# A streamed two-layer encoder trunk: 16 ring slots with the low parts in place, constants made on chip, four weight loads at a time

**Trace summary.** The page is one execution under the profiler, slowest core; times in us unless marked ns, Lnnn a source line. Parts: engine busy times, 40 slices in busy tenths (PEclk is TensorE's granted clock), DMA queues, the critical chain, the costliest instruction groups (busy, mean ns, idle before and its releaser), DMA issues.

```text
span 363.1 us, 3611 instructions; the slowest of 8 cores (358.2 to 363.1 us)
## 1 busy us (share of the span) xinstructions
PE 325.1 (90%) x1443; PEld 189.2 (52%) x1443; DVE 160.7 (44%) x164; ACT 142.6 (39%) x142; POOL 34.0 (9%) x45
## 2 busy tenths in 40 slices
PE   7696999988989899999999999999999978777764
PEld 7263377755764687777987765432233322221111
DVE  1325253994988589888988830131120000000002
ACT  3307465475565577777777341221022010102001
POOL 3422920151000000000000004000000000000000
PEclk9699998999999999999999999999988888888887
DMA  6999999999997999999999999999999999999970
GB/s 181 321 341 342 344 343 335 338 334 344 331 339 231 269 317 338 336 345 341 344 342 349 344 318 324 341 347 340 345 344 344 341 351 309 341 343 337 341 239 32
DMA packets 17240, 116.07 MB, mean 320 GB/s; under 512 B 2036, under 2 KB 2420, under 8 KB 4296
## 3 DMA queue, kind: packets, MB, share of 16 engines
q1 hardware_dynamic: 16576, 114.30, 93.7%
q10 hardware_dynamic: 520, 1.51, 1.5%
q0 software_dynamic: 128, 0.03, 0.1%
HBM read 115.57 MB, written 0.26 MB: 319 GB/s over the span
## 4 chain that ended last, share of the span: by engine, by line
PE 59%; DMA 24%; DVE 10%; issue 2%; ACT 2%; SPq 1%; POOL 1%; DVEq 0%; ACTq 0%
DMA ring<-stream 24%; PE psum L611 17%; PE psum L577 11%; PE psum L578 10%; PE psum L579 10%; DVE w_lo L1089 6%; PE psum L568 3%; PE psum L558 3%; ACT w_hi L332 2%; PE psum L669 1%; PE psum L672 1%; POOL probs L1052 1%; SPq L308 1%; PE psum L716 1%; PE psum L804 1%
## 5 line engine op out<-in xcount | busy, mean ns | idle before, releaser
L1089 DVE TENSOR_TENSOR w_lo<-ring,w_hi 128x2048 fp32r<-128x2048 f32 x48 | 109.8, 2296 | 40.1 <-PE psum L579 30.9
L332 ACT ACTIVATE w_hi<-ring 128x2048 fp32r<-128x2048 f32 x48 | 91.5, 1915 | 37.9 <-PE psum L579 33.2
L611 PE MATMUL psum<-ring,nT 128*64 128x512 f32 (+2 forms) x288 | 68.6, 617 | 7.1 <-DMA ring<-stream 6.9
L577 PE MATMUL psum<-w_hi,n_lo 128*128 128x512 f32 (+1 forms) x124 | 49.1, 396 | 4.9 <-DVE w_lo L1089 3.1
L578 PE MATMUL psum<-w_lo,n_hi 128*128 128x512 f32 (+1 forms) x124 | 47.8, 385 | 0.0
L579 PE MATMUL psum<-w_hi,n_hi 128*128 128x512 f32 (+1 forms) x124 | 47.6, 384 | 0.0
L611 PEld LDWEIGHTS psum<-ring,nT 128*64 128x64 f32 x288 | 21.3, 148 | 47.2 <-issue 45.6
L611 PE MATMUL psum<-ring,hT 128*64 128x512 f32 x88 | 25.4, 710 | 8.4 <-DMA ring<-stream 8.3
L577 PEld LDWEIGHTS psum<-w_hi,n_lo 128*128 128x128 f32 x124 | 23.6, 191 | 13.4 <-issue 5.8
L1261 DVE SCALAR_TENSOR_TENSOR gate<-psum,rstd,gate 128x512 f32<-128x512 f32 (+2 forms) x9 | 6.3, 703 | 53.4 <-PE psum L611 53.4
L600 PE MATMUL psum<-ring,nT 128*128 128x512 f32 (+1 forms) x56 | 23.9, 582 | 3.7 <-DMA ring<-stream 3.7
(11 more groups left out here) (185 smaller groups left out, 329.7 us busy)
## 6 DMA issues: line engine op xcount, KB each, us to landing
ring<-stream SPq DMA_DIRECT2D x101, 1024.0 KB, 15.1
ring<-stream SPq DMA_DIRECT2D x8, 768.0 KB, 28.5
ring<-stream SPq DMA_DIRECT2D x2, 512.0 KB, 32.3
con<-consts ACTq DMA_DIRECT2D x1, 608.0 KB, 15.4
x<-x_main SPq DMA_DIRECT2D x1, 512.0 KB, 6.2
poolw<-pool_w ACTq DMA_DIRECT2D x1, 512.0 KB, 20.0
xe<-x_extra ACTq DMA_DIRECT2D x1, 256.0 KB, 10.6
fgain<-final_gain SPq DMA_DIRECT2D x2, 128.0 KB, 27.3
```

The lines of the kernel that those rows point to most:

```text
L332: return nc.scalar.activation(dst, src, ACT.Copy, scale=scale)
L577: nc.tensor.matmul(out, lhs_lo[:, k, :], hi, start=start, stop=False)
L611: mm = nc.tensor.matmul(psum[h * HALF:(h + 1) * HALF, bank, 0:width], lhs(k), w[:, 2 * i + h, :], start=k == k_first, stop=k == k_last)
L1089: nc.vector.tensor_tensor(w_lo[:, j % LO_SLOTS, 0:WIDTHS[n]], ring[:, n % SLOTS, 0:WIDTHS[n]], w_hi[:, j % HI_SLOTS, 0:WIDTHS[n]].bitcast( ...
```

**Timings so far.**

| | before |
|---|---|
| time, median of 3 | 365.13 us (363.75 to 376.19) |
| span of the profiled execution | 363.1 us (cores 358.2 to 363.1) |
| TensorE busy | 325.1 us, 90% |
| VectorE busy | 160.7 us, 44% |
| ScalarE busy | 142.6 us, 39% |
| GpSimd busy | 34.0 us, 9% |
| moved by DMA | 116.07 MB, mean 320 GB/s |

**Reference program.**

```python
for l in range(2):                                   # D_MODEL 1024, D_FF 2816
    h = rmsnorm(x, norm_mix[l])
    proj = h @ w_in[l]                               # u 512, q 512, k 128, v 128
    a = multiscale_pool(u, pool_w[l], pool_scale[l]) @ w_branch_pool[l]   # windows 2, 4, 8, 16
    q, k = rope(q, pos), rope(k, pos)
    b = swa_sink_attention(q, k, v, sinks[l]) @ w_branch_attn[l]          # own and previous chunk
    gates = sigmoid(h @ w_gate[l] + b_gate[l])
    x = x + (g_a * a + g_b * b) @ w_out[l]
    h2 = rmsnorm(x, norm_ffn[l])
    x = x + (silu(h2 @ w_ffn_gate[l]) * (h2 @ w_ffn_up[l])) @ w_ffn_down[l]
return rmsnorm(x, norm_final)                        # all float32
```

**Patch.** The ring has 16 slots, each a tile of its own; the low part is written over the chunk it comes from, so that a slot is free only after its product. A load is issued only when the load four before it has landed. The identity and the pooling matrices are made on chip (memsets, `affine_select` on GpSimd), the masks become one column each, the rotation tables lose their repeats, and what is left of the constants (312 columns) comes with `x`. The final gain comes as two rows that TensorE spreads. The halo's pooling rows are computed in four quarters of the partitions, its keys and values in two halves. The residual is added in PSUM by TensorE, the last sum stands in two banks, the last weights come in two loads of half the columns, and the store goes from two queues.

```diff
-SLOTS = 12
-HI_SLOTS, LO_SLOTS = 3, 2
+SLOTS = 16
+HI_SLOTS = 3
+FLIGHT = 4
@@ weight_chunks, layer 1
-            for t in (HT // 2 - 1, HT - 1):
-                add((l, "down", 0), "w_ffn_down", (t,), both)
+            add((l, "down", 0), "w_ffn_down", (HT // 2 - 1,), both)
+            for c in range(0, BANK, BANK // 2):
+                add((l, "down", 0), "w_ffn_down", (HT - 1,), [(c, BANK // 2), (BANK + c, BANK // 2)])
@@ tiles
-        ring = tile("ring", [P, SLOTS, SLOT])
+        ring_at = end[0]
+        ring = [tile(f"ring{i}", [P, SLOT]) for i in range(SLOTS)]
+        ring_lo = [tile(f"ring_lo{i}", [P, SLOT], F32R, at=ring_at + 4 * SLOT * i) for i in range(SLOTS)]
         w_hi = tile("w_hi", [P, HI_SLOTS, SLOT], F32R)
-        w_lo = tile("w_lo", [P, LO_SLOTS, SLOT], F32R)
@@ the queue of the weights
                 if n >= SLOTS:
-                    if n - SLOTS in SPLIT:
-                        sp.wait_ge(lo_ready, SPLIT.index(n - SLOTS) + 1)
-                    else:
-                        sp.wait_ge(products, n - SLOTS + 1)
+                    sp.wait_ge(products, n - SLOTS + 1)
+                if n >= FLIGHT:
+                    sp.wait_ge(landed[(n - FLIGHT) % SLOTS], 16 * ((n - FLIGHT) // SLOTS + 1))
...
-            for h in range(2):
-                sp.dma_start(fgain[h * HALF:(h + 1) * HALF], final_gain[h:h + 1].to_broadcast([HALF, BANK])
-                             ).then_inc(fgain_in, 16)
+                if n == 0:
+                    sp.dma_start(xe[:], x_extra).then_inc(xe_in, 16)
+                if n == 8:
+                    sp.dma_start(poolw[:], pool_w).then_inc(poolw_in, 16)
+                if n == DONE[0, "ffn_both", 5] + SLOTS - 1:
+                    for strip in range(4):
+                        sp.dma_start(bias[32 * strip:32 * strip + 1], gate_bias[strip:strip + 1, 1, :]
+                                     ).then_inc(rows_in, 16)
+                    for h in range(2):
+                        sp.dma_start(fgain[32 * h:32 * h + 1], final_gain[h:h + 1]).then_inc(rows_in, 16)
@@ ScalarE
-            act.dma_start(con[:, 0:C_FIRST], consts[:, 0:C_FIRST]).then_inc(first_in, 16)
-            act.dma_start(xe[:], x_extra).then_inc(xe_in, 16)
-            act.dma_start(con[:, C_FIRST:], consts[:, C_FIRST:]).then_inc(con_in, 16)
...
+                act.wait_ge(products, LAST + h + 1)
+                nc.scalar.activation(sq[:, half], psum[:, B_SUM[h], 0:BANK // 2], ACT.Square, accum_out=ss[:, h:h + 1]
+                                     ).then_inc(s["squared2"], 1)
+            act.wait_ge(s["folded"], 2)
+            nc.scalar.activation(ms[:], psum[:, B_FOLD, 0:1], ACT.Sqrt, bias=eps[:], scale=1.0 / D_MODEL
+                                 ).then_inc(s["rooted2"], 1)
@@ TensorE, the halo
-                        nc.tensor.matmul(psum[0:HALF, B_E, 0:2 * KV_WIDTH], eT[:, k, :], wkv[:, k, :],
-                                         start=k == 0, stop=k == KT - 1)
                         for h in range(2):
-                            mm = nc.tensor.matmul(psum[EXTRA[h], B_E, 0:POOL_WIDTH // 2], eT[:, k, HALF - QUARTER:HALF],
-                                                  wu[:, k % 4, h * POOL_WIDTH // 2:(h + 1) * POOL_WIDTH // 2],
-                                                  start=k == 0, stop=k == KT - 1)
+                            nc.tensor.matmul(psum[h * HALF:(h + 1) * HALF, B_E, 0:KV_WIDTH], eT[:, k, :],
+                                             wkv[:, k, h * KV_WIDTH:(h + 1) * KV_WIDTH], start=k == 0, stop=k == KT - 1)
+                        for g in range(N_GROUPS):
+                            mm = nc.tensor.matmul(psum[EXTRA[g], B_EXT, 0:P], eT[:, k, HALF - QUARTER:HALF],
+                                                  wu[:, k % 4, g * P:(g + 1) * P], start=k == 0, stop=k == KT - 1)
@@ TensorE, the last products
+                    for c, half in enumerate(HALVES):
+                        nc.tensor.matmul(psum[:, B_SUM[c], 0:BANK // 2], ident, xf[:, half], start=True, stop=False)
...
-                        folded(B_DOWN[0], hidden_half, w, (t, HT // 2 + t), 0, HT - 1, BANK).then_inc(products, 1)
+                        add_down(t, lambda h, c: w[:, h, HALVES[c]])
+                        add_down(HT // 2 + t, lambda h, c: w[:, 2 + h, HALVES[c]]).then_inc(products, 1)
...
-                    for t in (HT // 2 - 1, HT - 1):
-                        folded(B_DOWN[0], hidden_half, take(2, BANK), (t,), 0, HT - 1, BANK).then_inc(products, 1)
+                    w = take(2, BANK)
+                    add_down(HT // 2 - 1, lambda h, c: w[:, h, HALVES[c]]).then_inc(products, 1)
+                    for half in range(2):
+                        w = take(2, BANK // 2)
+                        add_down(HT - 1, lambda h, c: w[:, h, :], (half,)).then_inc(products, 1)
@@ new function of TensorE
+                    def add_down(k, tile_of, halves=(0, 1)):
+                        for c in halves:
+                            for h in range(2):
+                                mm = nc.tensor.matmul(psum[h * HALF:(h + 1) * HALF, B_SUM[c], 0:BANK // 2], hidden_half(k),
+                                                      tile_of(h, c), start=False, stop=k == HT - 1)
+                        return mm
@@ GpSimd, before its first rotation
+            nc.gpsimd.affine_select(ident[:], ones[:], [[-1, P]], ALU.is_equal, 0.0, base=0, channel_multiplier=1
+                                    ).then_inc(ident_ready, 1)
...
+                for g in range(N_GROUPS):
+                    reach = (2 << g) - 1
+                    band = pool_main[part, g, part]
+                    mm = nc.gpsimd.affine_select(band, band, [[-1, HALF]], ALU.is_ge, 0.0, base=reach,
+                                                 channel_multiplier=1)
...
+            for g in range(N_GROUPS):
+                mm = nc.gpsimd.tensor_tensor(pool_main[:, g, :], pool_main[:, g, :], ident, ALU.subtract)
+            mm.then_inc(band_ready, 1)
@@ VectorE
-                if j >= LO_SLOTS:
-                    dve.wait_ge(products, SPLIT[j - LO_SLOTS] + 1)
-                nc.vector.tensor_tensor(w_lo[:, j % LO_SLOTS, 0:WIDTHS[n]], ring[:, n % SLOTS, 0:WIDTHS[n]],
+                nc.vector.tensor_tensor(ring_lo[n % SLOTS][:, 0:WIDTHS[n]], ring[n % SLOTS][:, 0:WIDTHS[n]],
                                         w_hi[:, j % HI_SLOTS, 0:WIDTHS[n]].bitcast(F32), ALU.subtract
                                         ).then_inc(lo_ready, 1)
...
-            for half in HALVES:
-                nc.vector.tensor_tensor(xf[:, half], psum[:, B_DOWN[0], half], xf[:, half], ALU.add
-                                        ).then_inc(s["x_done"], 1)
...
-                row_sum(ss[:, h:h + 1], sq[:, half]).then_inc(s["summed2"], 1)
+                nc.vector.tensor_tensor(final[:, half], psum[:, B_SUM[h], 0:BANK // 2], fgain[:, half], ALU.mult
+                                        ).then_inc(weighted, 1)
```

More of the change, by code:

```diff
@@ L30 @@
 QUARTER = CHUNK // 2
-EXTRA = [slice(HALF + h * QUARTER, HALF + (h + 1) * QUARTER) for h in range(2)]
+EXTRA = [slice(g * QUARTER, (g + 1) * QUARTER) for g in range(N_GROUPS)]
 PAIRS = 4
@@ L55 @@
 C_PART = C_SINK + DEPTH * PAIRS
[L56 to L61, removed]
+C_MASK = C_PART + 4
+C_ROPE = C_MASK + 4
+C_COUNT = C_ROPE + 2 * TURN
+C_ALL = C_COUNT + N_GROUPS * REACH
 STRIPS0 = [(i * BANK, min(BANK, D_FF - i * BANK)) for i in range(-(-D_FF // BANK))]
@@ L136, with trunk @@
 DONE = {label: n + 1 for n, (label, _) in enumerate(CHUNKS)}
-PLAIN = [0, 1, 2, 3] + [n for n, (label, _) in enumerate(CHUNKS) if label in ((0, "ffn_gate", 0), (0, "ffn_up", 0))][0:2]
+LAST = len(CHUNKS) - 2
+PLAIN = [0, 1, 2, 3, 4] + [n for n, (label, _) in enumerate(CHUNKS) if label in ((0, "ffn_gate", 0), (0, "ffn_up", 0))][0:2]
 SPLIT = [n for n, (label, _) in enumerate(CHUNKS) if label[0] == 0 and n not in PLAIN]
-def trunk(nc, x_main, x_extra, stream, consts, pool_w, gate_bias, final_gain, out):
+def trunk(nc, x_main, x_extra, stream, pool_w, gate_bias, final_gain, out):
     ctx = ExitStack()
@@ L184, in trunk @@
         nT = tile("nT", [P, KT, P])
+        n_hi_at = end[0]
         n_hi = tile("n_hi", [P, KT, P], F32R)
@@ L187, in trunk @@
         n_lo = tile("n_lo", [P, KT, P], F32R)
+        gate_at = end[0]
         gate = tile("gate", [P, 4, BANK])
@@ L202, in trunk @@
         kvA = tile("kvA", [P, 2 * KV_WIDTH])
+        kT_at = end[0]
         kT = tile("kT", [P, 2, 2, P])
@@ L206, in trunk @@
         y_hi = tile("y_hi", [P, N_GROUPS, P], F32R)
+        y_lo_at = end[0]
         y_lo = tile("y_lo", [P, N_GROUPS, P], F32R)
@@ L211, in trunk @@
         probsT = tile("probsT", [P, 2, PAIRS, P])
[L212 to L219, removed]
-        assert end[0] <= nc.sbuf_usable_end
+        assert end[0] <= nc.sbuf_usable_end
+        mix_a = tile("mix_a", [P, BANK], at=probs_at)
+        mix_b = tile("mix_b", [P, BANK], at=probs_at + 4 * BANK)
```

(141 more changed lines are left out.)

186 lines of the change are left out of this document (97 added, 89 removed).

**After the run.** New time over old: 0.970, so faster.

| | before | changed |
|---|---|---|
| time, median of 4 | 364.44 us (362.68 to 376.19) | 357.0 us (352.47 to 359.71) |
| ratio to before, 95% interval | 1 | 0.970 (0.961 to 0.980) |
| span of the profiled execution | 363.1 us (cores 358.2 to 363.1) | 353.9 us (cores 349.6 to 353.9) |
| moved by DMA | 116.07 MB | 115.29 MB |
| GpSimd busy | 34.0 us | 42.9 us |

The change made the kernel 3.0% faster. The medians take in every execution, while the ratio leaves out those that met the chip's slower state (358.19 and 359.71 us of the changed kernel, 376.19 us of the kernel before), so it is not 357.0 / 364.44. The same kernel on another chip, six executions, gave 355.6 us and 0.971 (0.968 to 0.974).

The account below looks back on a forecast made before the run. The weight stream was taken to bound the kernel. Pause 3.5, bytes 2, end 2 and shorter sums 0.9, less 0.5 for GpSimd, made 7.9 us off 365.1: 357.2 us, range 351 to 364.

Parts of the forecast that it names:

- The stream bounds the kernel: From 135 to 345 us the DMA share is 1.00 at 339 GB/s, while TensorE still has gaps.
- The pause: At layer 0's output product and second norm, 105 to 135 us: 5.3 us of stream lost, 3.5 us won by 16 slots.
- TensorE's lag: At the dip from 105 to 135 us, it uses up some of the 5.3 us, so 3.5 us are counted.
- early release: In the old ring, slots freed once their low part was made, about two chunks ahead of the product.
- Bytes: Constant load of 608 KB and two 128 KB gain loads shrink to about 160 KB: 0.7 MB or 2 us.
- The end: After the last awaited landing: 4.46 us of TensorE work becomes 2.5 us, 2 us won; shorter sums add 0.9 us.
- the last loads landing in order: At the kernel's end, at most four loads under way and the last in half columns give ordered landings, 2 us won.
- shorter sums: At the kernel's end, the residual add of 0.44 us and a reduction of like size go, 0.9 us.
- The limit of four loads: In the weight stream, the cap of four loads under way should be neutral with 3 MB still queued.
- GpSimd's new matrices: Matrix building on GpSimd ahead of its first rotations costs perhaps 0.5 us in the end.
- feared 10 us: GpSimd's small selects delay rotations by 10 us or more, layer 0 starts late, about 371 us; slower by over 2%: 0.06.

**Why the prediction was right, and which of its steps were not.**

The prediction of 357.2 us (351 to 364), faster by over 2% as the likeliest, agrees with the measured 357.0 us and 0.970. That the times meet within 0.2 us is partly luck: the changed kernel's four executions took 352.47, 355.82, 358.19 and 359.71 us. The forecast was a gain of 7.9 us; the medians differ by 7.4 us, but 3.0% are 10.9 us, and the median core of the profiled executions gained 10.2 us.

The main cause of the gain is the depth of the ring of weights: with four more slots the stream no longer stops between 105 and 135 us, which is 5.2 of the 10.2 us, about half. With the changed kernel's ring cut to 12 slots, on another chip, the kernel took 367.3 us, with 14 362.3 us, with 16 (and no limit on the loads) 360.1 us, beside 375.4 us for the kernel before on that chip; the rate in that stretch was 292, 332 and 336 GB/s. So there the slots are worth 7.2 of 15.3 us. The other 8.1 us come from the rest of the change: fewer bytes and a shorter end, and on the six cores of that chip with a clock of 0.86 to 0.93 a rate from 220 to 260 us of 318 to 331 GB/s, where the kernel before (with the limit of four added) had 287 to 303. Nothing in the prediction stands for the last of these, and no run takes it apart.

**The stream bounds the kernel.** Right. Its last packet came 8.5 us earlier on the median core and the median span fell by 10.2 us, while TensorE's busy time on the slowest core went up, from 325.1 us (clock 0.93) to 330.9 us (clock 0.89). The Trainium skill, "HBM Reference", section "Specifications (TRN2)", gives about 358 GB/s for each core when both cores of a domain stream. The trace agrees: from 135 to 345 us the slowest core got 339 GB/s before and 335 GB/s after the change, 94 to 95% of that, and the fastest single slice stands at 351 before and 358 after.

**The pause.** The prediction put its whole cost at 5.3 us and counted 3.5 us, as the old slots, freed when their low part was made, were taken to reach two chunks beyond their number, and TensorE's lag to use up some of what two more chunks bring. The term was too small: 5.2 us came back on the median core. The step that failed is that early release helped at the pause: 14 slots freed by the product, which by that reckoning equal the old ring, had next to no pause (332 GB/s), and 12 had it (292). Early release did help just after the worst moment: at 118.5 us the kernel before had issued 37 chunks with 23 multiplied, 14 apart, on 12 slots. But the pause begins at chunks 21 and 22, which are multiplied unsplit and free their slots by their product in either kernel. Loads are issued in order, so the releases behind those two count for nothing until they are done. On core 7 of the kernel before, first the unsplit products and then VectorE's low parts around them (start us, us, line, operation):

```profile
109.18 3.60 PE L600 MATMUL psum<-ring,nT 128*128 128x512 f32 x8
...
113.05 3.60 PE L600 MATMUL psum<-ring,nT 128*128 128x512 f32 x8
```

```profile
103.42 2.29 DVE L1089 TENSOR_TENSOR w_lo<-ring,w_hi 128x2048 fp32r<-128x2048 f32 x1 [0.38 <-ACT w_hi L332]
...
109.99 4.48 DVE L1089 TENSOR_TENSOR w_lo<-ring,w_hi 128x2048 fp32r<-128x2048 f32 x2
...
121.69 2.29 DVE L1089 TENSOR_TENSOR w_lo<-ring,w_hi 128x2048 fp32r<-128x2048 f32 x1 [3.22 <-PE psum L579]
```

One slot came free at 105.7 us, the next only with the product of chunk 21 near 112.6 us (the wait of 6.7 us), the third near 116 us; the low parts finished at 112 and 114.5 us had to wait behind it, and the following one came at 124 us. That is four or five slots in 18 us, where the stream fills six (18 / 3.1 us for 1 MB at 340 GB/s). For the pause the old ring was therefore one of 12, and the change deepened it by four. By 117.7 us the changed kernel has issued 38 of the 39 chunks that 23 products and 16 slots allow, so it has one slot to spare. With 14 slots the 37 issued by then, and with 12 the 35, were all that could be.

**Bytes.** The prediction had 0.7 MB and 2 us; it was 0.78 MB or 2.3 us by the rate, as another load of constants of 90 KB went too. It was not run alone; the 2.6 us that the changed kernel with 12 slots gained on the two cores with a clock of 0.96 to 0.98 holds bytes and end together.

**The end.** The prediction had 2 us from the last loads landing in order and 0.9 us from shorter sums, 2.9 us; measured from the last packet of weights it was 1.2 us on the median core. The step that failed is the landings. On the slowest core the old profile's chain of waits shows 4.46 us for 16 products behind the awaited landing, which the prediction took for four chunks that became available almost together. By the recorded landings they are the products of the last three loads, which came in order at 352.61, 353.97 and 355.19 us, the later two while TensorE was still at the load ahead. No weight load landed ahead of an earlier one on any core of any profile, with or without the limit. So there was little to win: behind the last landing the products took 1.1 us on six of the old cores and 1.9 and 2.1 us on the two whose clock stood at 0.81 at the end, and in the changed kernel 0.7 to 1.2 us. The 28 products that its chain shows in one run (3.27 us) are likewise of loads that landed in order, at 345.80, 347.03, 347.72 and 348.35 us. The shorter sums were worth more than forecast: from the last product to the end of the span it was 6.0 us and is 4.4 us, 1.6 us instead of 0.9. The Trainium skill, "DMA: Bandwidth & Descriptors", section "Why a DMA increments its semaphore by 16 and not by 1", says that up to 16 engines finish a transfer independently and only the full count means that it has landed. The trace agrees: the load that landed at 352.61 us had 15 of its 16 counts at 350.15 us.

**The limit of four loads.** Foreseen as neutral, and nearly so: in the kernel before it changed nothing (364.6 against 364.1 us on the two cores at the higher clock), in the changed one the time is 1.2 us (0.3%) shorter with it, for a reason that no run shows.

**GpSimd's new matrices.** The prediction deducted 0.5 us and feared 10 us. GpSimd did 8.9 us more work, but the second norm's product came at 117.1 and 117.7 us on cores 1 and 7, where it had come at 119.8 and 118.5 us: no cost is seen.

Against the forecast of 7.9 us the median core's 10.2 us hold 1.7 us more for the pause, 0.3 us more for bytes, 1.7 us less for the end, no 0.5 us for GpSimd, and some 1.5 us that no term accounts for. That the errors of pause and end cancel is luck.

**What to carry to other kernels.**

A ring that feeds a stream has to hold what TensorE is behind by at its worst moment, and its depth is counted by the rule that frees the slots just there: one in-order wait for a slot freed late cancels every early release behind it. With loads limited to four, the queue's waits, slot against landing, show how many slots are enough: 30.7, 14.7 and 0.5 us of waits for slots with 12, 14 and 16. Without the limit they do not: the queue of 16 slots then waited 33.5 us for slots in the same window, at full rate, as five or more loads were still under way. Measure the end of a kernel from the last packet and over all cores, not from one core's chain, and look at each core's clock there before comparing.

**What the runs showed that was not expected.**

- Two of the four slots remove nearly all of the pause (332 GB/s against 292), and 14.7 us of waiting for slots cost next to nothing there, as two or three loads were still under way meanwhile.
- The last two slots help cores with a lower clock elsewhere: at a granted clock of 0.82 from 135 to 220 us the rate was 324 to 330 GB/s with 14 slots and 336 to 338 with 16 (and no limit on the loads).
- Loads under way without limit took 25.0 us from issue to landing against 11.9 us, at the same rate.
- A lower clock reaches the stream. On the changed kernel's slowest core, core 4, at a granted clock of 0.81 from 135 to 200 us and 0.88 after, TensorE was busy 206 of 210 us and the rate fell to 289 GB/s in layer 1 (slice 29); its queue waited 45.9 us for slots freed by layer 1's products, where core 0, at 0.99, waited 0.9 us. Core 4 ended 3.5 us later. The clock alone does not explain that: core 5, at the same clock (0.81, then 0.89) and with 44.2 us of such waits, ended with the others, at 350.3 us.
